# State sums of block 0 as fp32 matmuls of unsplit operands in an 8-core hybrid attention and SSD layer

### Which function is being tuned?

```python
xbc = silu(causal_depthwise_conv(xbc, conv_w, conv_b))
xs, bm, cm = split_columns(xbc, (SSD_INNER, SSD_BC, SSD_BC))
...
xdt = (x.astype(jnp.float32) * dt[..., None]).reshape(...)
decay_to_end = jnp.exp(a_cs[..., -1:] - a_cs)
chunk_states = jnp.einsum('bclgn,bcghl,bclghp->bcghpn', bc, decay_to_end, xdt)
...
def step(state, inp):
    s_new, dec = inp
    return state * dec[..., None, None] + s_new, state
```

### What does the change do?

Block 0 is taken out of the list of blocks whose state sums use parts. `PARTED` names blocks 1 and 2. For block 0 `accumulate` runs one fp32 matmul for each of the four token tiles, on `btok` and `xw` as they are; `take` copies B once into `btok`; no `xw_hi` and `xw_lo` are written, by any engine. The two waits of PE on `xlo_ready` and `xsplit_ready` are not there in block 0. Blocks 1 to 3 stay.

```diff
-SPLIT_DVE = [key for key in TILES if key[1] < LAST and key[3] == 5]
-SPLIT_POOL = [key for key in TILES if key[1] < LAST and 2 <= key[3] < 5]
-
-XSPLIT = {(b, g): TILES[0:TILES.index(("x", b, g, 5)) + 1] for b in range(LAST) for g in range(GROUPS)}
+
+PARTED = range(1, LAST)
+SPLIT_DVE = [key for key in TILES if key[1] in PARTED and key[3] == 5]
+SPLIT_POOL = [key for key in TILES if key[1] in PARTED and 2 <= key[3] < 5]
+
+XSPLIT = {(b, g): TILES[0:TILES.index(("x", b, g, 5)) + 1] for b in PARTED for g in range(GROUPS)}
...
-                if b < LAST:
+                if b in PARTED:
...
-                    for c in range(NT - OT):
-                        mm = pe.matmul(bank_o[:, :], btok[:, pair, c, :], xw[:, c, :], start=(c == 0),
-                                       stop=(c == NT - OT - 1))
+                    n = NT if b < LAST else NT - OT
+                    for c in range(n):
+                        mm = pe.matmul(bank_o[:, :], btok[:, pair, c, :], xw[:, c, :], start=(c == 0), stop=(c == n - 1))
...
-                    if b == LAST:
-                        dve.tensor_copy(flat(btok, 3), bank_x[:, 0:3 * P]).then_inc(*taken.done())
+                    if b not in PARTED:
+                        n = NT if b < LAST else 3
+                        dve.tensor_copy(flat(btok, n), bank_x[:, 0:n * P]).then_inc(*taken.done())
                         return
```

### What does the profiler show before the change?

One profiled execution on the slowest core, in us unless ns is written; L12 is line 12 of the kernel. 1 busy time (PEld: TensorE's weight loads), 2 busy tenths in 40 slices (PEclk: granted clock), 3 DMA queues, 4 the chain that ended last, 5 costly groups with the idle time before them and its releaser, 6 DMA issues. The chain is left out here.

```text
span 986.9 us, 13674 instructions; the slowest of 8 cores (979.8 to 986.9 us)
## 1 busy us (share of the span) xinstructions
PE 882.4 (89%) x4936; PEld 756.0 (77%) x4936; DVE 727.5 (74%) x1200; ACT 411.1 (42%) x747; POOL 438.1 (44%) x247
## 2 busy tenths in 40 slices
PE   0478989999999999999999899899899979989975
PEld 0356767888888778888787798687787869979975
DVE  5866978688876788887677717867859765988854
ACT  2455744552433442344424334334235344545441
POOL 1643975621123211133123752633626675685652
PEclk9688989999999999999989999999999989999988
DMA  9799766596543674453445574564473343444541
GB/s 267 242 296 325 222 193 213 159 271 237 171 160 102 184 242 153 147 170 114 150 128 149 143 220 131 168 214 107 140 223 107 107 149 121 136 136 128 156 146 56
DMA packets 53011, 169.91 MB, mean 172 GB/s; under 512 B 5040, under 2 KB 14544, under 8 KB 51408
## 3 DMA queue, kind: packets, MB, share of 16 engines
q1 hardware_dynamic: 44576, 164.80, 53.8%
q10 hardware_dynamic: 8368, 4.23, 2.0%
HBM read 146.96 MB, written 22.05 MB: 171 GB/s over the span
## 5 line engine op out<-in xcount | busy, mean ns | idle before, releaser
L1880 POOL TENSOR_TENSOR w_lo<-w_raw,w_hi 128x1024 fp32r<-128x1024 f32 x106 | 262.6, 2486 | 250.5 <-ACT w_hi L932 250.2
L598 PE MATMUL ubank<-h_hi,w_hi 128*128 128x512 f32 (+3 forms) x944 | 346.1, 367 | 0.0
L600 PE MATMUL ubank<-h_hi,w_lo 128*128 128x512 f32 (+3 forms) x944 | 339.2, 359 | 0.0
L599 PE MATMUL ubank<-h_lo,w_hi 128*128 128x512 f32 (+3 forms) x944 | 338.7, 359 | 0.0
L600 PEld LDWEIGHTS ubank<-h_hi,w_lo 128*128 128x128 f32 x944 | 180.8, 192 | 26.2
L599 PEld LDWEIGHTS ubank<-h_lo,w_hi 128*128 128x128 f32 x944 | 181.4, 192 | 24.2 <-issue 0.5
L598 PEld LDWEIGHTS ubank<-h_hi,w_hi 128*128 128x128 f32 x944 | 181.2, 192 | 24.4 <-issue 0.5
L1439 DVE SCALAR_TENSOR_TENSOR conv<-ubank,prm,conv 128x509 f32<-128x509 f32 (+2 forms) x192 | 143.7, 749 | 25.9 <-ACT hist L1079 19.5
L932 ACT ACTIVATE w_hi<-w_raw 128x1024 fp32r<-128x1024 f32 x106 | 111.1, 1054 | 50.3 <-PE ubank L600 35.0
L1074 ACT ACTIVATE conv<-ubank,prm 128x512 f32<-128x512 f32 x64 | 49.6, 775 | 175.3 <-PE ubank L600 175.3
L1941 POOL TENSOR_TENSOR xw_lo<-xw,xw_hi 128x512 fp32r<-128x512 f32 x36 | 47.2, 1311 | 115.9 <-ACT xw_hi L1085 115.9
(11 more groups left out here) (245 smaller groups left out, 1486.8 us busy)
## 6 DMA issues: line engine op xcount, KB each, us to landing
w_raw<-w_tiles SPq DMA_DIRECT2D x106, 512.0 KB, 4.2
w_hi<-w_parts SPq DMA_DIRECT2D x60, 512.0 KB, 4.8
w_lo<-w_parts SPq DMA_DIRECT2D x60, 512.0 KB, 6.0
ada_w<-w_ada SPq DMA_DIRECT2D x12, 1024.0 KB, 17.5
w_parts<-w_hi SPq DMA_DIRECT2D x20, 512.0 KB, 4.6
w_parts<-w_lo SPq DMA_DIRECT2D x20, 512.0 KB, 5.5
xn<-x SPq DMA_DIRECT2D x4, 2048.0 KB, 17.5
csb<-cs_dram ACTq DMA_DIRECT2D x8, 512.0 KB, 8.0
```

Of the source, the lines that this page charges most:

```text
L598: pe.matmul(out_ap, a_hi, m_hi, start=first, stop=False)
L599: pe.matmul(out_ap, a_hi, m_lo, start=False, stop=False)
L600: return pe.matmul(out_ap, a_lo, m_hi, start=False, stop=last)
L1880: pool.tensor_tensor(w_lo[:, l % SLOTS, 0:n], w_raw[:, l % SLOTS, 0:n], w_hi[:, l % SLOTS, 0:n].bitcast(F32), ALU.subtract).then_inc(*lo_r ...
```

### How fast was the old version?

| | |
|---|---|
| median of 3 runs | 990.45 us (987.7, 990.45, 990.6) |
| time of the profiled execution | 988.66 us |
| span of its slowest core (core 1) | 986.9 us |
| PE busy | 882.4 us, 89% |
| DVE busy | 727.5 us, 74% |
| ACT busy | 411.1 us, 42% |
| POOL busy | 438.1 us, 44% |

### What happened to the run time?

The kernel needs nearly the same time, 0.4% less.

| | before | after |
|---|---|---|
| median | 990.45 us | 984.69 us (984.43 to 986.27, 5 runs) |
| ratio to before | | 0.996, 95% interval 0.9945 to 0.9975 |
| profiled execution | 988.66 us | 985.54 us |
| its slowest core | core 1, 986.9 us | core 2, 983.7 us |

A forecast was written before the change was run, and what follows sets the result against it. PE, 89% busy, was taken as the bound, with DVE's queue causing its block 0 waits. -3.6 - 2.37 + 0.06 + 1.24 = -4.67, a fifth back (+0.93): -3.74 us, 986.7 on the median; range 982.5 to 990.5.

The forecast's parts named there:

- DVE's queue: Block 0, group 0: 3.12 us of DVE work (2.40 on xw, 0.72 on B) goes ahead of the scaling's second half.
- The stall term: PE at `turn_h`, block 0: gain between 3.1 and 4.5 us, put at 3.6 including 0.5 for relief of DVE.
- shrink: DVE's instructions ahead of `turn_h` may keep their lengths or shrink, gates (L1468) named; 0.5 of a possible 1.4 us counted.
- The clock: PE behind `turn_h`, 130 to 140 us of core 1: the low clock stretch does not come, 2.37 us gained.
- One wait left: PE at `turn_h` on core 1: one wait of 0.9 to 1.4 us in place of 1.46 and 2.72, near 131.5 us.
- A state sum's price: PE, per group of block 0: four fp32 matmuls take 3.44 us against 2.82 for the parts, 0.62 us more.
- Groups 1 to 3: Block 0: group 1 costs +0.06 us, groups 2 and 3 together +1.24; their removed DVE, ACT and POOL work is hidden.
- Rival 2: Block 0: POOL's weight splits move up into DVE's gates, one gate costing DVE 1.5 us; -0.3 us, 990.1; chance 0.14.
- Downstream: Behind `turn_h`: later low clock stretches fall elsewhere and give back a fifth of the gain, +0.93 us.
- third rival: Block 3: new low clock stretches as on core 2, four costing +6.4 us; slower, up to 994.6; chance 0.05.
- fourth rival: The `turn_h` stall closes entirely and the low clock stretch at 505 us goes too: -7.9 us, 982.5; chance 0.08.
- bound on the dear side: State sum on PE: 16 passes at 0.235 us, 3.76 us, +0.94 over the parts.

The follow-up runs named there:

- Run 4: The changed kernel, but DVE still does the split steps of xw in group 0 and of B in group 1, results unread: 991.34 us, ratio 1.0022.
- run 5: The changed kernel, but ACT and POOL still write casts and differences of x tiles 2 to 4 in block 0: 987.2 us, ratio 0.9962.
- run 2: The changed kernel with only group 0 of block 0 summing unsplit, groups 1 to 3 keeping their parts: 986.93 us, ratio 0.9968.
- run 3: The changed kernel with only groups 1 to 3 of block 0 summing unsplit, group 0 keeping its parts: 988.05 us, ratio 0.9988.

### Why the prediction held, and where it did not

- **DVE's queue: held, and its size came right partly by luck.** Run 4 gives the gain back with three DVE instructions, run 5 keeps it with all of ACT's and POOL's. The stall term was -3.6. From turn 2 to `turn_h` core 1 took 32.43 us before (102.67 to 135.10) and core 2 takes 29.08 after (101.75 to 130.83): -3.35. DVE's queue gives the same sum. The work taken off is -2.40 and -0.72, as worked out. Two terms that I had not sized come on top: the gates stretched by POOL let the last `xw` of group 0 start 1.5 us later (15.85 us behind turn 2 before, 17.34 after), and the scaling holds DVE for 1.7 us less (1.27 and 0.44). So "shrink" was right for the scaling and wrong for the gates that I named for it; of the 0.5 put in as relief 0.2 was left, a gain of 1.7 less a loss of 1.5.
- **The clock: held.** -2.37 was charged for the low stretch. From `turn_h` to turn 7 core 1 took 8.30 us before and the changed kernel takes 5.98, -2.32. Run 4 brings the stretch back together with the waits.
- **One wait left: held, too large.** 0.67 us in place of 0.9 to 1.4. The rows themselves give PE free at 130.75 (130.12 and the 0.63 of the transposes) and the scaled x at 131.98, 1.2 us and not 1.4 apart; and PE comes 0.6 us later, held up at turn 4. The place "near 131.5" was for core 1, where it is now 128.76, because in that execution core 1 came to turn 2 3.0 us earlier.
- **A state sum's price: 0.62 was mis-sized.** From the sum's start to the next transposes in group 1 it takes 3.44 us (158.03 to 161.47), exactly as worked out:

```profile
158.03 3.60 PE L677 MATMUL bank_o<-xw,btok 128*128 128x512 f32 x8
161.47 0.60 PE L570 MATMUL bank_y<-ident,xn 128*128 128x128 f32 x4
```

  But the turn distance rises by 0.71: the first fp32 matmul starts 0.44 us behind the first transpose (196.00 to 196.44), the first one of the parts started 0.35 behind (194.48 to 194.83 before, both on core 2). The 0.09 at this edge was not in the term.
- **Groups 1 to 3: the direction held in sum, the terms were off.** Group 1 was put at +0.06 and gave -0.50, since further small waits (0.33 at 9 to 10) went that my rows did not show. Groups 2 and 3 were put at +1.24 and gave 1.43 - 0.48 = +0.95: "their removed work is hidden" failed at turn 19, where a wait of 0.48 us went.
- **Rival 2's mechanism was real, and I ranked it as an alternative.** POOL's weight splits did move up into DVE's gates. One of them costs 0.61 at turn 4, and another holds the 0.67 at `turn_h`. It came together with the forecast; the price of 1.5 us for one gate was near for DVE (2.41 - 0.68 = 1.7), but PE saw only 0.6, as DVE had slack. I had named "gates between 100 and 130 us grew" as a sign that the forecast is wrong. They grew in sum and it was not, because the work taken off DVE (3.1 us) and the shorter scaling (1.7) were larger.
- **Downstream: near in size, wrong in its working.** +0.93 was charged as "a fifth", from the gap of cores 1 and 2. That gap is mostly older: core 1 is 7.1 us behind at turn 2 already. Block 3 gave back 1.4 us on the mean of the cores, by more low stretches (7 to 16). That is the third rival's mechanism, in a smaller size: core 1 did become core 2's case and lost 3.9 us in block 3, of the 5.7 that it had gained up to turn 7. I had named that, too, as a sign of being wrong; of core 1's 5.9 us in the whole, 3.0 lie ahead of turn 2.
- **Not foreseen:** +0.82 in block 1 (turn 31). The -0.63 at turn 59 is the low stretch at the end of block 2, long on four cores and short on three before, short on five after; the fourth rival had it go altogether. The two nearly cancel.
- **The sum.** Forecast -3.74, measured -4.0 by the ratio. The two large terms were right within 0.3 us; that the rest came out small is in part luck, since +1.30 for groups 1 to 3 was too much by 0.85, and +0.93 downstream too little by about 0.5. The 2.0 us by which 986.7 lies above the measured median are for the most part the difference between the ratio and the medians (1.8 us).

### What carries over to other kernels?

Follow a saved instruction through the ordered queue of its engine to the wait that it feeds, also across the borders of the edit: here the split of B in group 1 decided about half of what the change brought up to turn 7 (2.8 of 5.7 us). Where a second engine stretches operations of that queue, expect terms of both signs and size them apart. Taking work off an engine that is not the bound moves its remaining work up in time, so look at which of the bounding engine's feeders it then runs beside. When comparing cores or kernels, measure distances between like events; end times hide that two cores came to the same instruction 7 us apart.

### What did the runs show that I had not expected?

- A DVE operation with two SBUF inputs (128 x 512) takes 0.68 us alone and 2.0 to 2.8 when it starts behind POOL's two-input subtraction; it then ends 0.55 us after POOL. An add of three columns took 1.12 in place of 0.23. An operation with one input from PSUM (`xw`, L1512) stayed at 0.68 beside POOL's work. The scaling, with one SBUF tensor as input, did not stay the same: 128x1024 took 0.80 to 1.89 us, and up to 2.84 in run 5. I did not test what holds it.
- The length of one wait does not tell whether a low stretch follows. In run 2 core 0 waited 2.06 us and showed 1.00 behind it, core 3 waited 1.87 and showed 0.83. In run 3 core 1 waited 2.75 and, ten us on, 1.97 and stayed at 1.00 in every stretch of 10 us from 110 to 150; core 0 waited 0.82, 0.76 and 2.27 and showed 0.83. What decides it I can't say.
- A state sum of four fp32 matmuls (512 columns) needs 3.44 us against 2.82 for twelve fp32r ones: 0.43 for each of the two records of an fp32 matmul, 0.235 for an fp32r matmul. The prediction's bound on the dear side, 3.76, was not reached.
